# Dilated attention: queries and keys projected with features on partitions, rotary embedding by a partition shuffle

## The diff under test

Queries and keys are projected with weights as the stationary operand: features on the output's partitions, 512 tokens as columns, three blocks (one per group) in place of four token tiles. ScalarE copies each block straight into the buffer that the scores read. After a part's third block VectorE rotates the first 32 partitions of all three blocks at once, 32 x 1536 elements: a product with the cosines, a partition shuffle that exchanges the halves, a product with the signed sines, a sum. This rotation is issued after the first half of the next part's first block. The transposes and their copies are gone. The order in which the halves of the next part's weights are made changes with the six steps that a part now has; two of its four low halves are made after the next part's first matmuls, and the second half of those waits for them. The first head projects its values first.

```diff
-                for i in range(4):
+                copied, next_made = [], more_parts if s_ == 2 else parts_by_block
+                for i in range(4 if s_ == 2 else 3):
                     j, bk, until = lring.take()
-                    to = V_[:, i, :] if s_ == 2 else sg
-                    steps = proj(bk[:, 0:384], three(w, DH, 0, 384, 128 * i, 128 * i + 128), ...,
-                                 [("a", to, bk[:, 0:384], None)], ...)
+                    if s_ == 2:
+                        steps = proj(bk[:, 0:384], three(w, DH, 0, 384, 128 * i, 128 * i + 128), w.ready, ths[i], until,
+                                     [("a", V_[:, i, :], bk[:, 0:384], None)], free)
+                    else:
+                        steps = proj(bk, three(w, DH, 128 * i, 128, 0, 512, True), w.ready, th, until, [("a", QK[:, 3 * s_ + i, :], bk, None)], free)
                     p = next(steps)
-                    more_parts(at_ + 1, 2 * i)
+                    if owed_parts:
+                        owed_made()
+                        p.more = [w.ready.ready]
+                    for turn in late:
+                        done.append(("rope_d", P.add("rope_d", *turn)))
+                    late = []
+                    next_made(at_ + 1, 2 * i)
                     yield
...
-                    n = P.add("rope_d", sg, rt, i, p, rt_until)
-                        m = P.add("qturn", [sg[:, 128 * gg:128 * gg + 128] for gg in range(3)], tb, ...)
...
+                if s_ == 2:
+                    done += copied
+                else:
+                    late = [(QK[0:32, 3 * s_:3 * s_ + 3, :], copied[-1:])]
...
             def pj1(n, p):
+                e.wait_all(p.more)
...
+            def rope_d(n, x, copied):
+                u, w = (a[0:32, :].rearrange("p (g n) -> p g n", g=3) for a in RTs)
+                cc, ss = (RC[0:32, 512 * c:512 * c + 512].unsqueeze(1).broadcast_to([32, 3, 512]) for c in range(2))
+                e.wait_all(copied)
...
+                tt(u, x, cc, ALU.mult)
+                e.o.stream_shuffle(w, x, [(i + 16) % 32 for i in range(32)]).then_inc(sem("rope_dm"))
...
+                tt(w, w, ss, ALU.mult).then_inc(sem("rope_dm"))
...
+                tt(x, u, w, ALU.add).then_inc(sem("rope_d"))
```

More of the change, by code:

```diff
@@ L23 @@
 FF = 2816
-CONST_WIDTHS = [("ident", 128), ("eps", 8), ("ones", 128), ("reset", 768), ("drope", 128), ("arope", 128),
-                ("cs64", 256), ("dil", 1280)]
+CONST_WIDTHS = [("ident", 128), ("eps", 8), ("ones", 128), ("reset", 768), ("arope", 128),
+                ("cs64", 256), ("dil", 1280), ("drope", 1024)]
 CW = {}
@@ L61, in shape_tables @@
     inv = 500000.0 ** (-np.arange(16) / 16.0)
-    ang = (t[:, :, None].astype(np.float32) * inv.astype(np.float32)[None, None, :]).astype(np.float32)
-    put("drope", np.stack([np.cos(ang), np.sin(ang)], 1))
+    ang = np.zeros((128, 512), np.float32)
+    ang[0:32] = np.arange(512).astype(np.float32)[None, :] * np.tile(inv.astype(np.float32), 2)[:, None]
+    put("drope", np.concatenate([np.cos(ang), np.where(p[:, None] < 16, -1, 1) * np.sin(ang)], 1))
     invf = (1.0 / (10000.0 ** (np.arange(0, 16, 2) / 16.0))).astype(np.float32)
@@ L237, in __init__ @@
         self.out, self.pairs, self.need, self.until, self.copies, self.free = out, pairs, need, until, copies, free
-        self.n, self.done = 0, []
+        self.n, self.done, self.more = 0, [], []
 class Norm:
@@ L1027, in build @@
         TMP2 = [AR[:, late_at + 1024 + 512 * c:late_at + 1536 + 512 * c] for c in range(2)]
-        SGs, RTs = [ar.get(384) for _ in range(2)], [ar.get(192) for _ in range(2)]
+        RTs, RC = [ar.get(1536) for _ in range(2)], ar.get(1024)
         first_at = ar.at
@@ L1042, in pair @@
                 return self.his[k // 2][:, k % 2, :], self.lo[:, k, :]
+        ORDER = lambda h: (0, 1, 2) if h else (2, 0, 1)
         SEQ = [[(128 * gg, 128, wb[:, 2304 * gg + 768 * s_ + 128 * h:2304 * gg + 768 * s_ + 128 * h + 128]) for gg in range(3)]
-               for h in range(6) for s_ in range(3)]
+               for h in range(6) for s_ in ORDER(h)]
         SEQ.insert(3, [(0, 256, wb[:, 6912:7168])])
@@ L1341, in build @@
             wuntil[slot] = (*wuntil[0], *wuntil[1])
-        dcs = con("drope").rearrange("p (c i n) -> p c i n", c=2, i=4)
+        P.add("ld", "tables", RC, A["k_const"][:, CW["drope"][0]:CW["drope"][1]], P.count["fence"], ())
         lring, oring = banks(3, 4), banks(7)
@@ L1347, in build @@
         oring.until[0] = out_until[7]
-        SG, RT, SB, PTb = Ring(*SGs), Ring(*RTs), Ring(*SBs), Ring(*PTbs)
+        SB, PTb = Ring(*SBs), Ring(*PTbs)
         sall, sall_until = PS[:, 0:3, :], [(*normed, *tr.until[0], *tr.until[1])]
@@ L1359, in more_parts, with owed_made, parts_by_block @@
                 high_made(p, step - 3)
+        owed_parts = []
+        def owed_made():
+            for p in owed_parts:
+                low_made(p, 2)
+                low_made(p, 3)
+            del owed_parts[:]
+        def parts_by_block(p, step):
+            if step == 3:
+                high_made(p, 0)
+            elif step == 4:
+                high_made(p, 1)
+                low_made(p, 0)
+                high_made(p, 2)
+            elif step == 5:
+                low_made(p, 1)
+                high_made(p, 3)
+                owed_parts.append(p)
         def memory_queries():
+            owed_made()
             w = parts[3]
@@ L1393, in head_project @@
             QK, V_ = qkT[h % 2], VV[h % 2]
-            done, late = [], None
+            done, late = [], []
             free = qk_until[h % 2]
-            for s_ in range(3):
-                at_ = 3 * h + s_ + (h > 0)
+            for n, s_ in enumerate(ORDER(h)):
+                at_ = 3 * h + n + (h > 0)
                 w = parts[at_]
                 parts_load(at_ + 1, spill_done)
-                for i in range(4):
+                copied, next_made = [], more_parts if s_ == 2 else parts_by_block
+                for i in range(4 if s_ == 2 else 3):
                     j, bk, until = lring.take()
-                    if s_ < 2:
-                        jg, sg, sg_until = SG.take()
-                    to = V_[:, i, :] if s_ == 2 else sg
-                    steps = proj(bk[:, 0:384], three(w, DH, 0, 384, 128 * i, 128 * i + 128), w.ready, ths[i], until,
-                                 [("a", to, bk[:, 0:384], None)], free if s_ == 2 else sg_until)
-                    p = next(steps)
-                    more_parts(at_ + 1, 2 * i)
+                    if s_ == 2:
[3 more added lines that the diff above has]
+                        steps = proj(bk, three(w, DH, 128 * i, 128, 0, 512, True), w.ready, th, until, [("a", QK[:, 3 * s_ + i, :], bk, None)], free)
+                    p = next(steps)
+                    if owed_parts:
+                        owed_made()
+                        p.more = [w.ready.ready]
[3 more added lines that the diff above has]
+                    next_made(at_ + 1, 2 * i)
                     yield
@@ L1412, in head_project @@
                     lring.done(j, *p.done)
[L1413 to L1421, removed]
-                    n = P.add("rope_d", sg, rt, i, p, rt_until)
[L1423 to L1433, removed]
-                    yield
-            qk_done[h] = done
+                    next_made(at_ + 1, 2 * i + 1)
+                    copied += p.done
+                    yield
+                if s_ == 2:
+                    done += copied
+                else:
+                    late = [(QK[0:32, 3 * s_:3 * s_ + 3, :], copied[-1:])]
+            for turn in late:
+                done.append(("rope_d", P.add("rope_d", *turn)))
+            qk_done[h] = latest(done)
         class Att:
@@ L3029, in rope @@
                 tt(x2, r4[2], r4[3], ALU.add).then_inc(sem(name))
[L3031 to L3035, removed]
+            def rope_d(n, x, copied):
+                u, w = (a[0:32, :].rearrange("p (g n) -> p g n", g=3) for a in RTs)
+                cc, ss = (RC[0:32, 512 * c:512 * c + 512].unsqueeze(1).broadcast_to([32, 3, 512]) for c in range(2))
+                e.wait_all(copied)
+                e.wait_ge("tables", 80)
+                e.wait_ge("rope_d", n - 1)
+                tt(u, x, cc, ALU.mult)
+                e.o.stream_shuffle(w, x, [(i + 16) % 32 for i in range(32)]).then_inc(sem("rope_dm"))
+                e.wait_ge("rope_dm", 2 * n - 1)
+                tt(w, w, ss, ALU.mult).then_inc(sem("rope_dm"))
+                e.wait_ge("rope_dm", 2 * n)
+                tt(x, u, w, ALU.add).then_inc(sem("rope_d"))
             def rope_a(n, sg, rt, i, ready, until):
@@ L3053, in da_x @@
                 e.wait_ge("da_s", n)
-                e.wait_ge("tables", 64)
+                e.wait_ge("tables", 80)
                 e.wait_all(a.p_until)
@@ L3082, in fnorm @@
                 e.wait_ge("fn_a", 3 * n)
-                e.wait_ge("tables", 80)
+                e.wait_ge("tables", 96)
```

## The computation

```python
for g, (window, dil) in enumerate(((128, 1), (512, 4), (2048, 16))):
    qkv = (h @ w_in[:, base:base + 3 * 768]).reshape(B, T, 3, 6, 128)
    q = partial_rope(qkv[:, :, 0], pos)       # the first 32 of the 128 features are rotated
    k = partial_rope(qkv[:, :, 1], pos)
    o, lse = dilated_group(q, k, qkv[:, :, 2], window, dil)
# partial_rope: x1, x2 = features 0..15, 16..31; (x1*cos - x2*sin, x1*sin + x2*cos)
```

## The kernel as it stood

| what | before |
|---|---|
| time, median of 3 | 3148.94 us |
| time of the profiled execution | 3144.42 us |
| its span | 3143.1 us |
| TensorE (PE) busy | 2878.8 us, 92% |
| VectorE (DVE) busy | 1616.9 us, 51% |
| ScalarE (ACT) busy | 1032.3 us, 33% |
| scores of the dilated attention, first to last start | 458.3 to 891.4 us |

### One profiled run, no edit

One profiled execution on the slowest core, in us unless ns is written; L12 is line 12 of the kernel. 1 busy time (PEld: TensorE's weight loads), 2 busy tenths in 40 slices (PEclk: granted clock), 3 DMA queues, 4 the chain that ended last, 5 costly groups with the idle time before them and its releaser, 6 DMA issues.

```text
span 3143.1 us, 44742 instructions
## 1 busy us (share of the span) xinstructions
PE 2878.8 (92%) x18722; PEld 2376.4 (76%) x18722; DVE 1616.9 (51%) x3375; ACT 1032.3 (33%) x2010; POOL 166.9 (5%) x234
## 2 busy tenths in 40 slices
PE   8988899899999998899699999999899897899998
PEld 6767688889976666688568888888666686578886
DVE  4333544445446355867763424333935677654444
ACT  3223423233234155333242212121415444332222
POOL 0000000000000000000000000000201245000001
PEclk9999999999999999899899999999999898899999
DMA  7433332122222210222512122121121110223231
GB/s 233 160 109 136 105 83 61 42 61 67 74 101 94 62 34 1 85 81 82 183 73 94 45 77 67 54 68 54 54 59 34 37 35 1 94 94 114 88 106 55
DMA packets 227973, 248.22 MB, mean 79 GB/s; under 512 B 5648, under 2 KB 193148, under 8 KB 226492
## 3 DMA queue, kind: packets, MB, share of 16 engines
q1 hardware_dynamic: 226864, 243.41, 24.2%
q0 software_dynamic: 576, 1.84, 0.3%
q10 hardware_dynamic: 332, 0.12, 0.0%
HBM read 234.08 MB, written 9.44 MB: 77 GB/s over the span
## 4 chain that ended last, share of the span: by engine, by line
PE 55%; DVE 8%; ACT 4%; issue 2%; DMA 1%; POOL 0%; SPq 0%; DVEq 0%; ACTq 0%; POOLq 0%
PE PS L2209 52%; PE PS L2213 2%; ACT AR L181 1%; ACT L176 1%; PE PS L2419 1%; DMA WR<-in_w_in 1%; DVE AR L3194 1%; DVE STAT L3126 1%; ACT EX L181 1%; DVE EX L3181 0%; DVE AR L2951 0%; ACT STAT L181 0%; DMA WR<-in_w_mod 0%; DVE OBl L3175 0%; DVE AR L2935 0%
## 5 line engine op out<-in xcount | busy, mean ns | idle before, releaser
L2209 PE MATMUL PS<-HI,WC 128*128 128x512 f32 (+2 forms) x1600 | 428.0, 353 | 0.6 <-DVE WC L3175 0.6
L2209 PE MATMUL PS<-AR 128*64 128x64 f32 (+7 forms) x3436 | 304.5, 270 | 64.2 <-ACT AR L181 25.6
L2209 PE MATMUL PS<-DW,DH 128*128 128x384 f32 (+1 forms) x1344 | 357.2, 348 | 0.9 <-DVE AR L2793 0.9
L2209 PEld LDWEIGHTS PS<-AR 128*64 128x64 f32 (+5 forms) x3436 | 256.3, 171 | 114.2 <-issue 35.9
L181 ACT ACTIVATE AR<-PS 128x512 f32<-128x512 f32 (+6 forms) x389 | 164.6, 450 | 541.6 <-PE PS L2209 414.5
L2209 PEld LDWEIGHTS PS<-HI,WC 128*128 128x128 f32 x1600 | 284.0, 189 | 42.4 <-DVE WC L3175 1.1
L2209 PE MATMUL PS<-LO,WC 128*128 128x512 f32 (+2 forms) x800 | 282.2, 353 | 0.0
L2209 PE MATMUL PS<-HT,WR 128*128 128x256 f32 (+1 forms) x928 | 260.2, 434 | 7.0 <-DMA WR<-in_w_in 3.6
L2209 PE MATMUL PS<-WR,HT 128*128 128x128 f32 (+2 forms) x1296 | 252.4, 353 | 12.0 <-ACT AR L181 5.0
L2209 PEld LDWEIGHTS PS<-DW,DH 128*128 128x128 f32 x1344 | 242.0, 192 | 9.7 <-issue 7.1
L181 ACT ACTIVATE EX<-PS 128x256 f32<-128x256 f32 (+2 forms) x158 | 66.5, 430 | 532.5 <-PE PS L2209 532.5
(11 more groups left out here) (457 smaller groups left out, 4895.7 us busy)
## 6 DMA issues: line engine op xcount, KB each, us to landing
WR<-in_w_ffn_in SPq DMA_DIRECT2D x40, 1024.0 KB, 7.0
WR<-in_w_in_b SPq DMA_DIRECT2D x51, 512.0 KB, 6.0
WR<-in_w_mod SPq DMA_DIRECT2D x12, 2048.0 KB, 8.0
WR<-in_w_mod SPq DMA_DIRECT2D x24, 1024.0 KB, 5.3
WR<-in_w_ffn_out SPq DMA_DIRECT2D x22, 1024.0 KB, 4.9
WR<-in_w_in SPq DMA_DIRECT2D x40, 512.0 KB, 5.0
WR<-in_w_out SPq DMA_DIRECT2D x8, 2048.0 KB, 11.6
WR<-in_w_in SPq DMA_DIRECT2D x4, 2048.0 KB, 7.8
```

The lines of the kernel that those rows point to most:

```text
L2209: mm = lambda o, l, r, start, stop: e.o.matmul(o, l, r, start=start, stop=stop, skip_group_check=True)
```

## Measured

Run time went up by 2.0%.

The changed kernel takes 3214.83 us (median of 4 runs, 3211.27 to 3216.11), beside 3147.76 us for the kernel before: a ratio of 1.0205, 95% interval 1.0189 to 1.0221. It is 67 us slower. Its profiled execution took 3216.11 us, with a span of 3214.8 us.

A forecast was written before the change was run, and what follows sets the result against it. The prediction took TensorE to bound the stage, with VectorE counting where TensorE waits for it. With 45 to 50 us lost and 30 saved, it forecast 16 us slower, 3165 us, between 3122 and 3190.

The forecast's parts named there:

- the first wait of a head: Rotation ahead of the copy of the second tile's transposed weights: TensorE has about 4 us of other work, then waits some 3 us.
- the clock: TensorE's clock, at 0.94 where it idles by turns, adds a little to the loss.
- VectorE bounds where PE waits for it: VectorE's work counts only where TensorE has to wait for it; a rotation of four operations takes an estimated 7.2 us.
- 30 us saved by the transposes and the waits of their copies: On TensorE: 15 us from 48 removed sets of three transposes, 15 us from copy waits over five overlapped heads.
- Two waits a head: TensorE waits behind both rotation blocks of a head, 3 us and 4 to 7 us; five heads lose about 45 us.
- The second wait of a head: Rotation ahead of the last tile's softmax: over 11 us against some 7 us of TensorE work, a wait of 4 to 7 us.
- The sum covers five overlapped heads: Waits were summed over five heads overlapped with attention: 45 to 50 us lost, 30 saved, 16 us slower.
- The stated other side: TensorE's queue of steps covers the blocks, no wait grows, the saved 30 us stand: 3119 us; chance 0.28 for faster.

## Review

### Why the prediction had the direction right and the size wrong

The main cause of the 67 us (3147.76 before, 3214.83 after): twice a head the rotation became one block of 7.1 us on VectorE, which takes its instructions in order, ahead of copies and maxima that TensorE (PE) soon waits for. With the rotation cut to 16 of 512 columns, and all else as changed, the kernel took 3128.06 us, 87 us less than the changed kernel and 21 us less than the one before (3148.87 us beside that run). With all of the rotation, but in three pieces of 2.8 us, it took 3148.92 us. The forecast had 45 to 50 us lost against 30 saved; the loss was 93 us. Three of its terms failed: the first wait of a head, the clock, and the first head.

- *VectorE bounds where PE waits for it, and four operations on 1,536 columns take 7.2 us.* Right: 7.1 us, by rows of 1740 to 1872 ns. The Trainium skill, page "VectorE: DVE Perf Modes", section on the TRN2 errata, gives (N+151)/0.96 ns for a float32 sum of two tensors on N columns, which is an estimate of 1757 ns at 1,536 columns; the trace agrees, with 1746 ns for the sum and 1740 and 1746 ns for the two products.
- *30 us saved by the transposes and the waits of their copies.* Right in size for the stretch from the first to the last score: with the short rotation it took 403.4 us against 433.2 before, 29.8 us less. The parts fit worse than their sum: PE's idle time fell by 6.6 us (21.0 to 14.3), where the forecast had 15, and its busy time by 23.2 us, for the transposes and the faster clock (0.98 to 1.00) together. That the sum came out is in part luck.
- *Two waits a head, 3 us and 4 to 7 us, 45 us for five heads.* There are ten waits, one behind each rotation, 56 us in all; against the kernel with short rotations the idle time in the stretch is 53.2 us more. The second wait of a head was as forecast, in cause and size: 4.1 to 5.6 us. The first failed: 6.2 to 7.4 us in place of 3, so 32.5 us for five heads in place of 15. The forecast gave PE 4 us of other work ahead of the copy of the transposed weights. In the trace PE stopped 1.6 us after such a rotation began (498.81 to 500.40), since the last two blocks of the same tile already needed that copy; in other heads it was another small operation behind the rotation, such as a maximum of the memory attention. The total of 45 came within 11 us only because the second waits were put near the top of their range (some 30 us for five, where they took 23.6).
- *The clock adds a little.* This step failed by the most. PE ran the same 2,073 instructions for 414.5 us at a granted clock of 0.91 in the changed kernel and for 389.1 us at 1.00 with short rotations: 25.4 us, about half of what the waits cost themselves, where the forecast added at most 5. Behind a wait of 6.2 us matmuls of 512 columns were 0.43 us apart, ahead of it 0.225. The Trainium skill, page "TensorE: Matmul & The Clock Gate", Part 1, says that the default state is throttled and activity releases it, and has 426.7 ns for 512 columns at 1.2 GHz; the trace agrees with 0.43 us.
- *The sum covers five overlapped heads.* This step failed too: the first head, which overlaps no attention, was left out. There PE waited for 13.3 us for two late halves of weights that stood behind the key rotation and the context norms, and the stretch up to the first score grew by 14.7 us. With these halves made one step earlier the kernel took 3199.09 us, 15.7 us less. With short rotations and the halves left late the wait was still 7.0 us, so the new place of the halves costs about half of it and the length of the rotation the other half.

Put together for the changed kernel: 29.8 us saved, 53.2 us of waits and 25.4 us of clock lost in the scores' stretch, 14.7 us lost ahead of it, which makes 63.5 us up to the last score. The medians differ by 67 us, the two profiled spans by 72 us; in these the remaining 8 us lie behind the last score, in stages that are the same in both kernels. There the five traces took from 2251.6 us (the kernel before) to 2259.8 us (the changed one), and the kernel with short rotations 2259.4 us, so this difference does not go with the long rotation, and its cause is open. The stated other side, that the queue of steps covers the blocks, held for a rotation of 0.8 us: that kernel gained 21 us.

What stays open beside that: how much of the gain of the short rotations is due to the transposes alone, since no run took them away without the coarser steps.

### What to carry to other kernels

When small operations on an engine that works in order are merged into a large one, look at what stands behind it in that engine's queue, and compare the length of the merged block with the slack of the engine that waits: here an estimate of 0.9 to 2.6 us was free (the block's 7.1 us less two of the waits, 6.2 and 4.5 us). Against a rotation of 0.8 us, 7.1 us in one piece cost 87 us, where the same work in pieces of 2.8 us, though 14 us more in all, cost 21. A wait of PE (TensorE) has to be priced with the slower clock behind it, here 25 us on top of 53. Look also at the stages where the overlap isn't yet running: there the same block may stand ahead of something else.

### What the runs showed of the hardware beyond that

The clock's price went with the idle time. Three of the kernels run the same PE instructions between the first and the last score (2,073 of them in two traces, 2,071 in the third). With short rotations PE was idle for 14.3 us there and busy for 389.1 us, at a granted clock of 1.00. With the rotation in pieces of 2.8 us it was idle for 27.5 us, in waits of up to 3.0 us, and busy for 396.3 us, at 0.98. With the whole rotation it was idle for 67.5 us, in waits of up to 7.4 us, and busy for 414.5 us, at 0.91. Against the first, 13.2 us more of idle time came with 7.2 us more of busy time, and 53.2 us with 25.4 us: about half a microsecond for each microsecond of waiting in both.

On VectorE the columns set the time of an operation, and the partitions hardly did. The rotation's products and sums took 675 to 680 ns on 32 partitions and 512 columns; an operation on two tensors with 128 partitions and 512 columns took 692 ns in the changed kernel. So the rotation with features on partitions, which fills 32 of them, took 85.3 us of VectorE in all, where the six small operations on 128 partitions and 48 columns that it replaced took 46.6 us (26.9, 10.0 and 9.7 us by line).
